# A second mixture of experts whose weight units hold a slice of both experts of a pair

**Trace summary.** One profiled execution on the slowest core, in us unless ns is written; L12 is line 12 of the kernel. 1 busy time (PEld: TensorE's weight loads), 2 busy tenths in 40 slices (PEclk: granted clock), 3 DMA queues, 4 the chain that ended last, 5 costly groups with the idle time before them and its releaser, 6 DMA issues. The chain is left out here.

```text
span 1888.2 us, 23754 instructions
## 1 busy us (share of the span) xinstructions
PE 1603.2 (85%) x9872; PEld 778.1 (41%) x9872; DVE 451.1 (24%) x751; ACT 254.9 (13%) x466; POOL 115.8 (6%) x267
## 2 busy tenths in 40 slices
PE   7999998676656768698899999889998899988897
PEld 6665545333323334474533333333333333333333
DVE  2632313110101101596422122121221212211122
ACT  3224222000000001214310000000000000000001
POOL 0030000793000000000000000000000000000000
PEclk9999998887788888898799999999999999999999
DMA  9656866999999999723588999999999999999995
GB/s 328 220 197 253 271 248 206 426 427 428 428 428 428 428 428 426 247 89 146 235 345 365 428 428 428 428 428 428 428 428 428 427 428 428 428 428 428 428 428 219
DMA packets 90559, 683.76 MB, mean 362 GB/s; under 512 B 18135, under 2 KB 21384, under 8 KB 53640
## 3 DMA queue, kind: packets, MB, share of 16 engines
q1 hardware_dynamic: 86466, 678.20, 87.3%
q10 hardware_dynamic: 4038, 4.79, 0.8%
HBM read 681.91 MB, written 1.05 MB: 362 GB/s over the span
## 5 line engine op out<-in xcount | busy, mean ns | idle before, releaser
L1430 PE MATMUL ps<-ring,hT 128*64 128x512 f32 x2048 | 466.3, 612 | 57.7 <-DMA ring<-in_w_dram 57.6
L1430 PEld LDWEIGHTS ps<-ring,hT 128*64 128x64 f32 x2048 | 159.4, 140 | 361.8 <-issue 360.1
L1425 PE MATMUL ps<-ring,hT 128*32 128x256 f32 x2048 | 161.6, 481 | 96.1 <-DMA ring<-in_w_up_dram 61.9
L1473 PE MATMUL ps<-ring,Wp 128*64 128x512 f32 x992 | 216.3, 594 | 14.3 <-ACT Wp L1514 14.3
L1425 PEld LDWEIGHTS ps<-ring,hT 128*32 128x32 f32 x2048 | 81.5, 133 | 177.1 <-issue 123.5
L1473 PEld LDWEIGHTS ps<-ring,Wp 128*64 128x64 f32 x992 | 69.9, 137 | 150.9 <-issue 133.0
L1564 DVE TENSOR_SCALAR Wp<-ps 128x1024 f32<-128x1024 f32 x16 | 19.6, 1225 | 462.9 <-PE ps L1430 462.9
L1507 ACT ACTIVATE mod<-Wp 128x1024 f32<-128x1024 f32 x16 | 17.0, 1061 | 794.9 <-DVE Wp L1564 794.9
L1002 PE MATMUL ps<-ring,hT 128*128 128x512 f32 (+1 forms) x288 | 120.8, 573 | 0.0
L1469 PE MATMUL ps<-ring,m_hidT 128*32 128x512 f32 x480 | 68.3, 720 | 31.0 <-DMA ring<-in_w_down_dram 31.0
L1002 PEld LDWEIGHTS ps<-ring,hT 128*128 128x128 f32 x288 | 53.4, 190 | 57.4 <-issue 55.8
(11 more groups left out here) (459 smaller groups left out, 1427.7 us busy)
## 6 DMA issues: line engine op xcount, KB each, us to landing
ring<-in_w_dram SPq DMA_DIRECT2D x190, 2048.0 KB, 17.1
ring<-in_w_gate_dram SPq DMA_DIRECT2D x32, 2048.0 KB, 19.2
ring<-in_w_up_dram SPq DMA_DIRECT2D x32, 2048.0 KB, 19.9
ring<-in_w_down_dram SPq DMA_DIRECT2D x30, 2048.0 KB, 21.2
ring<-in_w_in_dram SPq DMA_DIRECT2D x14, 2048.0 KB, 16.4
ring<-in_w_ada_dram SPq DMA_DIRECT2D x12, 2048.0 KB, 11.1
ring<-in_w_out_dram SPq DMA_DIRECT2D x4, 2048.0 KB, 16.6
Wp<-in_w_down_dram SPq DMA_DIRECT2D x2, 2048.0 KB, 11.0
```

The costliest lines, as they stand in the source:

```text
L1425: ins = nt.matmul(ps[r:r + 32, u // 2, c:c + 256], xgT[:, t, x:x + 32], w[:, 512 * t:512 * t + 512].rearrange("q (p b s) -> q b p s", b=2, ...
L1430: ins = nt.matmul(ps[64 * e:64 * e + 64, b, :], xgT[:, 2 * u + t, 64 * e:64 * e + 64], w[:, c:c + 512], start=False, stop=u == 3 and t == ...
L1473: ins = nt.matmul(ps[r, C0 + h, :], hidT[:, 4 * u + t, r], w[:, c:c + 512], start=u == 0 and t == 0, stop=4 * u + t == FT - 1, tile_positi ...
```

**Timings so far.**

- timed runs (3): 1890.36 us median, 1889.26 to 1890.51
- span of the profiled execution: 1888.2 us (no time of its own is given for it)
- TensorE matmul busy: 1603.2 us (85%)
- VectorE, ScalarE busy: 451.1 us (24%), 254.9 us (13%)
- moved by DMA: 683.76 MB, 362 GB/s over the span
- up matmuls of the second mixture (L1430): 2048, 466.3 us busy, 57.7 us idle before them, 57.6 of it ended by the weight DMA
- down matmuls (L1473, ring only): 992, 216.3 us busy, 14.3 us idle before them, ended by ScalarE
- weight loads of the second mixture: 190 to the ring and 2 to `area`, 2048 KB each; ring: 17.1 us from issue to landing

**Computes.**

```python
logits = (hf @ w_router + b_router)
top_val, top_idx = lax.top_k(logits, 4)
gates = jax.nn.softmax(top_val, axis=-1)
...
def expert_block(args):
    xb, e = args
    gu = xb @ w1[e] + b1[e]
    gate, up = jnp.split(gu, 2, axis=-1)
    gate = jnp.minimum(gate, 7.0)
    up = jnp.clip(up, -7.0, 7.0)
    glu = gate * jax.nn.sigmoid(1.702 * gate)
    return ((up + 1.0) * glu) @ w2[e] + b2[e]
...
x = x + g2 * moe(h)       # then a last rmsnorm
```

**Change tried.** Before, a unit is two k-tiles of the up matrix (or four of the down matrix) of one expert. After, it is one k-tile of the up matrices of both experts (or two of the down matrices), so each partition takes two runs of 8 KB, one from each expert. TensorE waits for one unit, runs 16 matmuls with it and frees its place before it waits for the next one. Units, their size, their number and the number of matmuls are the same; which row of a matrix lies in which k-tile is the same too. The first mixture's code is only unindented.

```diff
+        def pair_dst(ap):
+            return ap.rearrange("p (a n) -> p a n", a=2)
         def moe2_dst(k):
-            return ring[:, k % RING, :]
+            return pair_dst(ring[:, k % RING, :])
         def moe2_src(e0, j):
-            e = bass.ds(e0 + j % 2, 1)
+            e = bass.ds(e0, 2)
             if j < 8:
-                return A["w1_2"][0, e, :, :].rearrange("a (p u t) n -> (a p) u (t n)", u=4, t=2)[:, j // 2, :]
-            return A["w2_2"][0, e, :, :].rearrange("a (p u t) n -> (a p) u (t n)", u=2, t=4)[:, j // 2 - 4, :]
+                return A["w1_2"][0, e, :, :].rearrange("a (p u) n -> p u a n", u=8)[:, j]
+            return A["w2_2"][0, e, :, :].rearrange("a (p u t) n -> p u a (t n)", u=4, t=2)[:, j - 8]
...
+                        if not first:
+                            for t in range(2):
+                                arrived(2 * u + t)
+                                w = place(2 * u + t)
+                                for b in range(4):
+                                    for e in range(2):
+                                        c = 2048 * e + 512 * b
+                                        ins = nt.matmul(ps[64 * e:64 * e + 64, b, :], xgT[:, 2 * u + t, 64 * e:64 * e + 64], w[:, c:c + 512],
+                                                        start=False, stop=u == 3 and t == 1, skip_group_check=True)
+                                ins.then_inc(used, 1)
+                            continue
                         arrived(2 * u)
                         arrived(2 * u + 1)
...
+                        if not first:
+                            for k in range(2):
+                                arrived(j + k)
+                                w = place(j + k)
+                                for t in range(2):
+                                    for h in range(2):
+                                        for e in range(2):
+                                            r = slice(64 * e, 64 * e + 64)
+                                            c = 2048 * e + 1024 * t + 512 * h
+                                            kt = 4 * u + 2 * k + t
+                                            ins = nt.matmul(ps[r, C0 + h, :], hidT[:, kt, r], w[:, c:c + 512], start=kt == 0,
+                                                            stop=kt == FT - 1, tile_position=(0, 64 * e), skip_group_check=True)
+                                ins.then_inc(used, 1)
+                            continue
                         arrived(j)
                         arrived(j + 1)
...
-                        sp.dma_start(area[:, 0, :], moe2_src(0, AT)).then_inc(aside2[0], 16)
+                        sp.dma_start(pair_dst(area[:, 0, :]), moe2_src(0, AT)).then_inc(aside2[0], 16)
...
-                        sp.dma_start(area[:, 1, :], moe2_src(0, AT + 1)).then_inc(aside2[1], 16)
+                        sp.dma_start(pair_dst(area[:, 1, :]), moe2_src(0, AT + 1)).then_inc(aside2[1], 16)
```

More of the change, by code:

```diff
@@ L1416, in pe_pair @@
                         arrived(2 * u)
                         arrived(2 * u + 1)
-                        for t in range(KC if first else 2):
-                            for b in range(2 if first else 4):
+                        for t in range(KC):
+                            for b in range(2):
                                 for e in range(2):
                                     w = place(2 * u + e)
[L1422 to L1431, removed]
@@ new lines, in pe_pair @@
+                                    r, c = 64 * b + 32 * e, 256 * (u % 2)
+                                    x = 64 * (u % 2) + 32 * e
+                                    ins = nt.matmul(ps[r:r + 32, u // 2, c:c + 256], xgT[:, t, x:x + 32],
+                                                    w[:, 512 * t:512 * t + 512].rearrange("q (p b s) -> q b p s", b=2, s=2)[:, b],
+                                                    start=t == 0, stop=t == KC - 1, tile_position=(0, r), skip_group_check=True)
@@ L1466, in pe_pair @@
                                     c = 1024 * t + 512 * h
[L1467 to L1474, removed]
+                                    r, x = 64 * h + 32 * e, 64 * (t // 2) + 32 * e
+                                    ins = nt.matmul(ps[r:r + 32, C0 + u, :], hidT[:, 2 * u + t % 2, x:x + 32], w[:, c:c + 512],
+                                                    start=t == 0, stop=t == 3, tile_position=(0, r), skip_group_check=True)
                         ins.then_inc(used, 2)
```

**Effect.** New time over old: 1.0035, so close to no change.

The kernel takes 1896.7 us after the change (median of 6 runs, 1895.21 to 1897.43), against 1889.85 us before (6 runs, 1889.23 to 1890.51): a ratio of 1.0035, 95% interval 1.0024 to 1.0045. The profiled execution took 1897.2 us, with a span of 1895.4 us against 1888.2.

The account below looks back on a forecast made before the run. The prediction took the second mixture to be bound by its weight stream. 13 us more for the stream and 7 us less at its two ends made about 5.7 us slower, 1896 us, between 1883 and 1904.

Parts of the forecast that it names:

- the weight stream bounds the stage: Second mixture: for 700 us the DMA share is full at 428 GB/s and TensorE waits for weights.
- The price of a further run: Second mixture's stream: 128 additional packets of 8 KB runs make 0.074 us per unit, 13 us over some 176 units.
- The gain at the start: Full ring at 944: freed singly, the first place comes free after half a couple, so the stream restarts about 3.5 us sooner.
- The gain at the end: After the last up unit lands, only half of the couple's 7.09 us is left, 3.5 us less before the down matmuls.
- The forecast of 5.7 us more: Whole kernel: 13 us more for the stream, 7 us less at its two ends, about 5.7 us slower, 1896 us.
- the three terms: Second mixture's stream: 13 us lost to additional packets, 3.5 us gained at the restart, 3.5 us gained at the end.
- The strongest other side: Second mixture: 2 KB stretch slow for another cause, 8 KB runs keep 428 GB/s, 1883.3 us; faster by over 0.2%: chance 0.25.
- The worse case: Second mixture's loads: reading two experts at a 64 KB pitch costs more than the packets, 1905 us or above; no own chance.

**Why the prediction was right.**

The change makes the kernel about 7 us slower because the weight stream of the second mixture, which sets its time, fell from 428 to 421 GB/s when the 16 KB that each partition takes of a unit (a load of 2 MB) came in two runs of 8 KB in place of one. With the two runs alone, and the units still handled in couples (two waited for and freed together), the kernel took 1903.42 us, 13.8 us more than the 1889.61 of the kernel before on the same chip. With one run of 16 KB and units waited for and freed singly it took 1883.81 us, 5.8 us less (a run of the same amount of work, whose matmuls do not meet their own weights). The change, which does both, took 1896.7 us against 1889.85.

Point by point:

- That the weight stream bounds the stage held. For 700 us the DMA share was 1.01 before and after; only the rate differed, and TensorE's matmuls were less busy after (612.9 against 629.1 us) although the kernel was slower.
- The price of a further run was worked out from a stretch at the start of the kernel where 2 MB units of other matrices come in runs of 2 KB at 387 GB/s: 0.074 us per unit for 8 KB runs, 13 us in all. Measured were about 0.08 us per unit, and 13.6 us of stream in the trace. The 0.08 is the difference between 2.097 MB at 421 and at 428 GB/s; rates are read to 1 GB/s, so it is known to about 0.01, and 0.074 lies within that. That the stretch of 2 KB runs is slow by its runs and by nothing else was assumed. It is borne out by the straight line through 2 KB and 16 KB, which gives 421.6 GB/s at 8 KB and 409.4 at 4 KB: the runs with these sizes showed 421 and 410.

| run on each partition | runs per 2 MB unit | GB/s | us per unit |
|---|---|---|---|
| 16 KB | 128 | 428 | 4.90 |
| 8 KB | 256 | 421 | 4.98 |
| 4 KB | 512 | 410 | 5.12 |
| 2 KB | 1024 | 387 | 5.42 |

- From 128 to 1024 runs a unit takes 0.52 us more, which over 896 further runs, spread evenly over 16 DMA engines, is 9.3 ns of an engine's time for each (0.52 / 896 x 16), an estimate. With one expert's slice cut in two, and the second expert not touched, the kernel took 1903.67 us at the same 421 GB/s, so it is the number of runs and not the two matrices.
- The Trainium skill's page "DMA: Bandwidth & Descriptors" states, in its section "Why small descriptors are slow (HBM only)", a fixed cost of about 3 cycles per packet, beside 32 bytes of descriptor metadata for each DMA operation, and holds that joining consecutive descriptors to one packet pays only at 256 B and below. At the 850 MHz that the page gives for the fabric, 3 cycles are 3.5 ns, an estimate without the metadata. The price measured here is 9.3 ns per run, which the profile counts as one packet, and for the size of the price the measurement decides. No run here joins descriptors; what was changed is how many bytes lie side by side.
- The gain at the start, 3.5 us because the first place of the ring comes free after one unit in place of two, held: the first refill was issued 3.7 us after the mixture's first matmul, not 7.1, and the stream's second restart came 3.2 us earlier, counted from there.
- The gain at the end, 3.5 us because half as many matmuls follow the last up unit, held: after that unit landed, 3.65 us of them were left in place of 7.09, and the time from the stream's last bytes to the end of the span fell from 25.4 to 21.7 us.
- The forecast of 5.7 us more came out at 6.9 in the timed runs and at 7.2 in the two profiled spans. Its own terms, 176 units at 0.074 us less 7.1, make 5.9 and not 5.7, which changes nothing at this precision. In the traces the three terms measured +13.6, -3.2 and -3.7 us; the other 0.6 us of the 7.2 is a later start of the stage, and that start varied from 943.1 to 945.6 us over six traces.
- The strongest other side, that 8 KB runs keep 428 GB/s and 1883.3 us results, had the right price for its condition: with single handling and 16 KB runs the kernel took 1883.81 us. The condition fell. The worse case, in which reading two experts at a 64 KB pitch costs more than the packets do, did not occur either: with two experts and with one the stream ran at 421 GB/s, which is what the count of runs gives.

**What to carry to other kernels.**

Where a weight stream fills the DMA engines, look at the length of the contiguous run: here the rate fell by 1.6% from 16 KB to 8 KB, and a stage of the same kernel that loads in shorter runs gave the whole line beforehand. Smaller units of work save once, at the start and the end of the stream, while a slower stream costs on every unit; so count the units first (0.08 us on each of some 176 outweighs 7 us at the ends). To have both, seek a unit that is used singly and still loads in one long run. Here that was measured for its time alone, 1883.81 us; a kernel that also multiplies the right weights in this way was not built.

**What was not expected of the hardware.**

With units in couples, TensorE waited in turns of about 2.5 and 1 us for its weights, and the couple after the longer wait ran slower; the last two couples of up units of the kernel before, in its timeline:

```profile
1835.41 8.78 PE L1430 MATMUL ps<-ring,hT 128*64 128x512 f32 x32 [2.57 <-DMA ring<-in_w_dram]
...
1845.22 7.09 PE L1430 MATMUL ps<-ring,hT 128*64 128x512 f32 x32 [1.03 <-DMA ring<-in_w_dram]
```

The granted clock of 1830 to 1840 us was 0.83 on the mean, that of 1840 to 1850 was 1.00. In it the clock was 0.50, the 1.2 GHz level, from 1836.4 to 1839.4 us, behind the idle time of 2.57 us and the first matmuls after it, and 1.00, the 2.4 GHz level, again from 1839.4 on. With units used singly the waits near the end are 1.3 us each. Over the 700 us from 1100 to 1800 us the clock was 1.00 in both kernels that use units singly, and 0.98 to 0.97 in the four that use couples, whatever the length of their runs. The higher clock gained nothing that shows here: with 16 KB runs the stream moved 428 GB/s at a clock of 0.98 and of 1.00, and TensorE waits for it.
